# A shorter router chain, and earlier places for the first experts' weights, in a two-layer mixer and mixture-of-experts encoder

## The chip, the cores and the metric

One core of a Trainium2 chip runs the whole program. The metric is device time in microseconds. PE multiplies matrices (PEld is its weight load), DVE (VectorE) and ACT (ScalarE) work on vectors, SP (SyncE) issues the transfers from HBM, and sixteen DMA engines carry them out. POOL only clears a few buffers.

## The reference

The input is 256 tokens of 1,024 features in f32, and there are two layers. A layer has two halves.

- The mixer: RMS norm, one projection to 5,376 columns, sliding-window attention with 8 query and 2 key heads and a sink, a two-direction gated linear recurrence with 4 heads, a gated merge of both, an output projection, and the residual.
- The experts: RMS norm, a router, 32 experts, and the residual. The router is hierarchical: softmax over 4 groups, the best group wins; inside it the best two of 8 experts are taken, with softmax weights normalised over the two and multiplied by the group's probability. Ties go to the lower index. Each expert is `(silu(h @ w_gate) * (h @ w_up)) @ w_down` with matrices of 1024x512, 1024x512 and 512x1024, and its results are added to its tokens with their weights.

A final RMS norm closes the model. Every expert's three matrices are read once per layer, 2 MiB each, so 192 MiB per layer.

## The kernel before, in words

The five engines run programs written out by hand, joined by counted semaphores (`wait(engine, name, layer, count)`). Each engine works strictly in the order of its own program; a wait holds up all that is behind it on that engine, and no other.

**Places for weights.** Weights land in places of 128 x 4096 f32, 2 MiB each. Six of them (0 to 5, `ring`) are a ring for the mixer's weights and then for the experts. Places 6, 7 and 8 (`late0`, `late1`, `gate`) hold mixer values until late in the mixer, place 9 (`ahead`) is for weights alone, and place 10 (`wide`) holds the normalised tokens. `place` (L81) says where load k of expert e goes (k = 0 gate, 1 up, 2 down). From expert 5 on the experts alternate between two sets of three places.

**SyncE's queue.** SyncE issues all weight loads in one fixed order (L421 to L503). Each waits for the place's last reader. `load` (L416) and `wait_used` do that for the ring, `part_in` (L458) for the experts. Its table (L464) gives experts 3 to 7, then a loop takes two experts per turn; from expert 8 on, a gate or up load waits for the gate-and-up product of the expert before last (`gu_mm`), a down load for its down product (`down_mm`). Expert 1's up and down wait for the halves of the output projection (`wout_mm`), expert 3's up for the last logits (`logit_mm`).

**PE and the router.** Behind the mixer, PE's order (L1014 to L1034) interleaves the output projection of the second tile of 128 tokens (`mix_out`, in halves of 512 columns), the transposes of the new tokens (`turn_mixed`), the logits (`logits`, 36 columns) and a few counting products (`places`). VectorE adds the residual (`mixed`), copies the transposed tokens out (`turned_mixed`), forms the inverse root (`inverse_root`, L1428, logarithm and exponential from ScalarE and one Newton step) and chooses the experts (`route`, L1686; one call per tile of tokens). Most VectorE operations there are linked: each waits for the one before it. While VectorE works on the second tile, PE runs three products of 512 columns whose result nobody reads (`stay_warm`, L749).

**An expert.** Every expert has 32 token slots; a loop behind them takes what overflows. VectorE builds a selection matrix (`select`), PE gathers the selected tokens (`gather`, L768), ScalarE copies them out (`rows_out`), PE turns them (`rows_turn`), VectorE applies the gain (`tokens_in`, L1782), PE forms the gate and up products (`gate_up`, L783), ScalarE and VectorE the hidden layer, PE the down product (`down`), and the result is added with its weights (`add_up`). The gather of expert e+1 runs under expert e. Only expert 0 has its gather, copy and turn in the open. Experts 0 to 5 are written out on PE, 6 to 27 loop.

**The softmax.** VectorE's order around the first attention group is: product of unit 3 (`silu_unit`), product of unit 4, then mask, maximum and normalisation of the scores (`sink_max`, `prob_in`). PE turns the normalised scores (L617) between its projection units.

Of the kernel before, what the change touches and what calls it, by code (L numbers as in the profile page):

```python
# [26 lines left out]
ALU = mybir.AluOpType  # L27
# [30 lines left out]
LOOP_E = 6  # L58
# [22 lines left out]
def place(l, e, k):  # L81
# [16 lines left out]

def expert_loads_on(l, s, e_end):

    return sum(place(l, e, k) == s for e in range(e_end) for k in range(3))
# [7 lines left out]
def loads_till(l, e, k):  # L109

    s = place(l, e, k)
    return loads_before(l, s) + mixer_loads(l, s) + expert_loads_on(l, s, e) + 1


def constants():
# [23 lines left out]
    put("falling", np.arange(NE, 0, -1)[None])  # L139
# [4 lines left out]
def layers_program(nc, t):  # L144

    ctx = ExitStack()
    with ctx:
# [116 lines left out]
        gexp = cut(hvf, 680, NT, GROUPS)  # L264
        grid = cut(ogf, 0, MAX_OVER, NE)
# [5 lines left out]
        ss, rs0, rstd, rs1, rs2, ssh = sm(0), sm(2), sm(4), sm(6), sm(28), sm(30)  # L271
# [20 lines left out]
        SPREAD_B = OB[0][:, 0:S]  # L292
        LB = UB
# [74 lines left out]
        def _(sp):  # L368
# [51 lines left out]
            for l in range(DEPTH):  # L420
                for i in range(W_IN_LOADS):  # L421
# [1599 lines left out]
```

How the kernel before makes its waits and increments, by code:

```python
        def wait(eng, name, l, k):  # L338
            s, per = PEV[name]
            eng.wait_ge(s, l * per + k)
# [25 lines left out]
        @block.sync  # L367
# [52 lines left out]
            for l in range(DEPTH):  # L420
                for i in range(W_IN_LOADS):
                    n = min(512, IN_W - 512 * i)
                    dst, src = slot3(slot_of(l, i), KC, n), w_in[l].rearrange("(c p) n -> p c n", p=P)
                    if l == 0 and i == 0:
                        sp.dma_start(dst[:, :, 0:256], src[:, :, 0:256]).then_inc(s_first, 16)
                        sp.dma_start(dst[:, :, 256:n], src[:, :, 256:n]).then_inc(landed[slot_of(l, i)], 16)
                        continue
                    if l == 0 and i == 1:
                        for half in range(2):
                            sp.wait_ge(s_x[half], 16)
                    load(l, i, dst, src[:, :, 512 * i:512 * i + n])
                    if i == RING - 1:
                        if l > 0:
# [49 lines left out]
                    with sp.Fori(0, MAX_OVER) as j:  # L483
                        with sp.If(j < over):
                            e = sp.value_load(ctl[0:1, bass.ds(j + 1, 1)], min_val=0, max_val=NE - 1)
                            for k in range(3):
                                sp.dma_start(*expert_load(l, e, k, place(l, DEPTH_E + 1, k))).then_inc(OV[l]["landed"], 16)
                            sp.wait_ge(OV[l]["down"], j + 1)
                            sp.sem_inc(OV[l]["sp_past"], 1)
                        with sp.Else():
```

## Time and profile before

| | |
|---|---|
| median of 3 runs | 1395.13 us (1391.23 to 1400.14) |
| the profiled execution | 1391.4 us, of which the span is 1389.6 |
| mean granted clock of the profiled execution | 0.962 |
| PE, PEld, DVE, ACT busy | 85%, 53%, 37%, 25% of the span |
| moved from HBM | 465.60 MB, 336 GB/s over the span |

The span holds two layers of about 690 us each. In each some 255 to 260 us are the mixer and the router, and the rest the experts. In the page's 40 slices the DMA engines are near their full rate from the 9th slice to the 21st and from the 29th to the 39th, and well below it in the mixers. Times in the views are microseconds from the span's start; a row of the timeline is one instruction, or several merged, with the idle time of its engine before it and what ended that.

### The profile page before, as it was taken

What the parts mean: (1) busy time and instruction counts of PE and PEld (TensorE: products, weight loads), DVE (VectorE), ACT (ScalarE), POOL (GpSimd) and SP (SyncE); (2) the same over time, 40 slices, a digit from 0 to 9 for tenths busy, and PEclk for the clock granted to TensorE, in tenths of its full rate; (3) what the DMA queues carried; (4) which work ended last, traced back from release to release, by engine and by line L of the source; (5) the groups of instructions that cost most, each with busy time, mean ns of one, the idle gap of its engine ahead of it and who ended that gap; (6) DMA issues with size and microseconds to landing.
All of it is one profiled execution on the core that took longest, in us unless ns stands there. A gap on an engine that the chain in (4) does not pass through costs nothing.

```text
span 1389.6 us, 27173 instructions
## 1 busy us (share of the span) xinstructions
PE 1177.1 (85%) x11398; PEld 740.2 (53%) x11398; DVE 517.1 (37%) x1187; ACT 350.4 (25%) x996; POOL 4.0 (0%) x10
## 2 busy tenths in 40 slices
PE   8999999899777777777799999998986776777785
PEld 7788886444333333334487888854443433333343
DVE  3554443553232322322345535335433232232323
ACT  2437630122111111111124467101211111111112
POOL 0000000000000000000000000000000000000000
PEclk9999999999999999999999999999999999899998
DMA  9923364799999999999994233558999999999996
GB/s 338 324 92 122 122 242 182 308 399 420 428 430 425 429 429 429 425 430 426 415 393 146 93 137 126 225 227 344 416 427 428 428 429 427 428 428 429 427 426 259
DMA packets 69029, 467.62 MB, mean 337 GB/s; under 512 B 15145, under 2 KB 19425, under 8 KB 44130
## 3 DMA queue, kind: packets, MB, share of 16 engines
q1 hardware_dynamic: 68370, 465.61, 82.0%
q8 instruction: 50, 0.82, 0.2%
q10 hardware_dynamic: 592, 1.06, 0.2%
q14 instruction: 17, 0.14, 0.0%
HBM read 465.60 MB, written 1.05 MB: 336 GB/s over the span
## 4 chain that ended last, share of the span: by engine, by line
PE 52%; DMA 36%; DVE 6%; issue 3%; ACT 2%; SPq 1%; ACTq 0%; DVEq 0%
DMA late<-in_w_expert_up 33%; PE score L788 14%; PE unit L580 13%; PE unit L577 7%; PE turn L810 3%; DMA ring<-in_w_expert_up 3%; DVE yaT L1791 3%; PE out L731 2%; PE unit L731 2%; PE score L660 1%; PE score L715 1%; PE unit L703 1%; PE turn L703 1%; PE out L715 1%; PE turn L802 1%
## 5 line engine op out<-in xcount | busy, mean ns | idle before, releaser
L788 PE MATMUL score<-late,qT 128*32 128x256 f32 x1792 | 138.6, 473 | 81.0 <-DMA late<-in_w_expert_up 71.3
L1790 DVE TENSOR_SCALAR yaT<-yaT 64x256 f32<-64x256 f32 x64 | 18.3, 285 | 503.7 <-ACT qT L1272 503.7
L580 PE MATMUL unit<-wide,ring 128*128 128x256 f32 x896 | 199.0, 380 | 0.0
L580 PEld LDWEIGHTS unit<-wide,ring 128*128 128x128 f32 x896 | 168.2, 190 | 24.8 <-issue 3.0
L788 PE MATMUL score<-ring,qT 128*32 128x256 f32 x2176 | 138.6, 407 | 50.5 <-issue 46.6
L788 PEld LDWEIGHTS score<-late,qT 128*32 128x32 f32 x1792 | 68.6, 131 | 149.4 <-issue 126.3
L788 PEld LDWEIGHTS score<-ring,qT 128*32 128x32 f32 x2176 | 81.2, 113 | 104.4 <-issue 68.1
L772 PE MATMUL score<-x,ft 128*32 128x256 f32 x1024 | 130.1, 636 | 0.8 <-DVE ft L1745 0.3
L1271 ACT ACTIVATE yaT<-score 64x256 f32<-64x256 f32 x64 | 24.2, 378 | 402.3 <-PE score L788 402.3
L1791 DVE RECIPROCAL yaT<-yaT 64x256 f32<-64x256 f32 x64 | 111.7, 1745 | 2.2
L577 PE MATMUL unit<-ring,wide 128*128 128x256 f32 x448 | 98.8, 380 | 0.8 <-DMA ring<-in_w_in 0.8
L577 PEld LDWEIGHTS unit<-ring,wide 128*128 128x128 f32 x448 | 84.3, 190 | 12.9 <-DMA ring<-in_w_in 1.0
L810 PE MATMUL turn<-ring,ft 128*32 128x256 f32 x1088 | 66.7, 382 | 9.2 <-ACT ft L1281 5.0
L802 PEld LDWEIGHTS turn<-const,ft 128*128 128x128 f32 x128 | 20.1, 207 | 100.2 <-issue 100.2
L823 PE MATMUL unit<-junk,at_sb 32*128 32x256 f32 x512 | 72.5, 400 | 1.0 <-ACT junk L1327 1.0
L823 PE MATMUL out<-junk,at_sb 32*128 32x256 f32 x512 | 72.5, 400 | 0.0
L802 PE MATMUL turn<-const,ft 128*128 128x128 f32 x128 | 30.5, 320 | 41.1 <-DVE ft L1793 41.0
L810 PE MATMUL turn<-gate,ft 128*32 128x256 f32 x960 | 58.0, 382 | 5.7 <-ACT ft L1281 5.0
L772 PEld LDWEIGHTS score<-x,ft 128*32 128x32 f32 x1024 | 29.0, 118 | 60.3 <-issue 59.7
L1278 ACT ACTIVATE qd<-score 128x256 f32<-128x256 f32 x64 | 24.6, 384 | 139.2 <-PE score L772 139.2
L1302 ACT ACTIVATE junk<-turn 128x256 f32<-128x256 f32 x60 | 23.0, 384 | 128.2 <-PE turn L810 128.2
L810 PEld LDWEIGHTS turn<-ring,ft 128*32 128x32 f32 x1088 | 32.9, 109 | 34.7 <-issue 12.9
(262 smaller groups left out, 1314.8 us busy)
## 6 DMA issues: line engine op xcount, KB each, us to landing
ring<-in_w_expert_gate SPq DMA_DIRECT2D x34, 2048.0 KB, 18.8
ring<-in_w_expert_up SPq DMA_DIRECT2D x34, 2048.0 KB, 23.2
ring<-in_w_expert_down SPq DMA_DIRECT2D x34, 2048.0 KB, 21.5
late<-in_w_expert_gate SPq DMA_DIRECT2D x28, 2048.0 KB, 18.5
late<-in_w_expert_up SPq DMA_DIRECT2D x28, 2048.0 KB, 23.0
gate<-in_w_expert_down SPq DMA_DIRECT2D x28, 2048.0 KB, 23.4
ring<-in_w_in SPq DMA_DIRECT2D x19, 2048.0 KB, 17.9
ring<-in_w_out SPq DMA_DIRECT2D x4, 2048.0 KB, 8.0
```

What stands on the lines that cost most here:

```text
L577: m = pe.matmul(b[:, 256 * a:256 * a + 256], h[:, c, P * a:P * a + P], w[:, c, c0:c0 + 256], start=(c == 0), stop=(c == KC - 1))
L580: m = pe.matmul(b[:, 256 * a:256 * a + 256], w[:, c, c0 + P * a:c0 + P * a + P], h[:, c, :], start=(c == 0), stop=(c == KC - 1))
L703: m = pe.matmul(UA[i][:, 256 * a:256 * a + 256], w[:, c, f:f + P], yaT[:, c, :], start=(c == 0), stop=(c == 3))
L715: m = pe.matmul(UH[i][:, 256 * a:256 * a + 256], w[:, c, f:f + P], yhT[:, c, :], start=(c == 0), stop=(c == 3))
L731: m = pe.matmul(ACC[tt][half][:, :], merged[:, c, P * tt:P * tt + P], w[:, c % 4, 512 * half:512 * half + 512], start=(c == 0), stop=(c == ...
L772: m = pe.matmul(part(GB, 0)[32 * q:32 * q + 32, :], sel[:, b, tt, :], x[:, tt, :].rearrange("p (f c) -> p c f", c=KC)[:, 2 * q:2 * q + 2, ...
L788: m = pe.matmul(part(HB, b)[32 * q:32 * q + 32, :], hs[:, b, c % 2, c // 2, :], (wg, wu)[q // 2][:, c, :].rearrange("p (m j) -> p m j", j= ...
L802: m = pe.transpose(HT_B[:, P * j:P * j + P], hid[:, b, j::2], ident)
L810: m = pe.matmul(part(YB, b)[32 * q:32 * q + 32, :], hidT[:, b, j, 32 * half:32 * half + 32], wd[:, half, j, 256 * q:256 * q + 256], start= ...
L823: return pe.matmul(part(SUMS[q], tt), selT[32 * q:32 * q + 32, b, tt, :], ysb[32 * q:32 * q + 32, b, :], start=start, stop=True, skip_grou ...
L1278: return A(hrow, part(GB, 0), ACT.Copy)
L1791: own(V.reciprocal(g, g))
```

## The change

Five things are edited.

1. Expert loads. Expert 4 ("the fifth") gets its gate and up in two halves each, the first pair behind half of expert 0's gate-and-up product (`gu_half`), the second behind the whole. Expert 7 ("the eighth") takes the places of expert 3 for gate and up. The table of experts 3 to 7 has a new order, and experts 8 and 9 are written out on SyncE, the loop starting at 10. Experts 6 and 7 are written out on PE.
2. Expert 0. Its gate and up are loaded by row blocks of 128, and its tokens are gathered turned: PE multiplies blocks of the tokens by the selection (`first_tokens`), so that ScalarE's copy and the transposes fall away for it.
3. The output projection of the second tile's last 512 columns runs as two quarters with accumulators of their own, each with its own add, square, transposes and copy.
4. The router's choice uses VectorE's Max (the eight largest of a row) twice instead of three maxima with tie breaks, with a key that is 1/64-scaled for values equal to the second best and larger for the best. The Newton steps are an operation or two shorter, and the roots read their sums directly on ScalarE.
5. Order: the first `sink_max` goes ahead of the product of unit 4; half of an attention up-projection goes behind the last recurrence output; the three dummy products become one each of 512, 128 and 256 columns at three points.

The diff, cut to its core:

```diff
-LOOP_E = 6
+TURN_AT = ((0, 0), (0, 4), (1, 0), (1, 4), (1, 6))
+MIXED = ((0, 0, 4), (0, 4, 8), (1, 0, 4), (1, 4, 6), (1, 6, 8))
+LOOP_E = 8
...
         return (3 * a, 3 * a + 1, 3 * b + 2)[k]
+    if e == LOOP_E - 1:
+        return (AHEAD, WIDE, 3 * b + 2)[k]
     return ((6, 7, 3 * a + 2), (3 * b, 3 * b + 1, 8))[e % 2][k]
...
-    put("falling", np.arange(NE, 0, -1)[None])
+    put("falling", np.arange(NE, 0, -1)[None] / 64.0)
...
+                if first:
+                    return slot3(s, KC, FE), w[l, e, :, :].rearrange("(c p) f -> p c f", c=KC)
                 return slot3(s, KC, FE), w[l, e, :, :].rearrange("(p c) f -> p c f", c=KC)
...
-                    wait(sp, "wout_mm", l, n - W_IN_LOADS - 1)
+                    wait(sp, "wout_mm", l, (1, 3)[n - W_IN_LOADS - 2])
...
-                for e, k, used in ((3, 1, ("logit_mm", NT)), (4, 0, ("gu_mm", 1)), (4, 1, ("gu_mm", 1)), (3, 2, ("down_mm", 1)),
-                                   (4, 2, ("down_mm", 2)), (5, 0, ("gu_mm", 2)), (5, 1, ("gu_mm", 2)), (5, 2, ("down_mm", 3)),
-                                   (6, 0, ("gu_mm", 3)), (6, 1, ("gu_mm", 3)), (6, 2, ("down_mm", 4)),
-                                   (7, 0, ("gu_mm", 6)), (7, 1, ("gu_mm", 6)), (7, 2, ("down_mm", 6))):
+                part_in(DEPTH_E, 1, WIDE, ("logit_mm", NT))
+                for half, used in ((0, "gu_half"), (1, "gu_mm")):
+                    wait(sp, used, l, 1)
+                    for k in range(2):
+                        s = place(l, DEPTH_E + 1, k)
+                        d, src = expert_load(l, DEPTH_E + 1, k, s)
+                        sp.dma_start(d[:, 4 * half:4 * half + 4, :], src[:, 4 * half:4 * half + 4, :]).then_inc(landed[s], 16)
+                for e, k, used in ((3, 2, ("down_mm", 1)), (5, 0, ("gu_mm", 2)), (5, 1, ("gu_mm", 2)), (4, 2, ("down_mm", 2)),
+                                   (6, 0, ("gu_mm", 3)), (6, 1, ("gu_mm", 3)), (5, 2, ("down_mm", 3)), (7, 0, ("gu_mm", 4)),
+                                   (7, 1, ("gu_mm", 4)), (6, 2, ("down_mm", 4)), (7, 2, ("down_mm", 5))):
                     part_in(e, k, place(l, e, k), used)
+                for e in range(LOOP_E, LOOP_E + 2):
+                    for k in range(3):
+                        part_in(e, k, place(l, e, k), ("down_mm" if k == 2 else "gu_mm", e - 1))
...
+            def mix_quarters(l, quarters, chunks):
+                for c in chunks:
+                    w = slot3(slot_of(l, W_IN_LOADS + 2 + c // 4), 4, D)
+                    for q in quarters:
+                        m = pe.matmul(LAST_Q[q - 2], merged[:, c, P:2 * P], w[:, c % 4, 256 * q:256 * q + 256],
+                                      start=(c == 0), stop=(c == KC - 1))
+                    if c in (3, KC - 1):
+                        inc(m, "wout_mm")
...
+            def first_tokens(tt):
+                for c in range(KC):
+                    at = P * (c % 2) + SLOTS * (c // 2)
+                    m = pe.matmul(part(GB, 1)[:, at:at + SLOTS], x[:, tt, P * c:P * c + P],
+                                  sel[:, 0, tt, :], start=(tt == 0 and c == 0), stop=(tt == NT - 1), skip_group_check=True)
+                return m
...
-                mix_out(l, 1, (1,), range(4))
-                turn_mixed(l, (2,))
-                mix_out(l, 1, (1,), range(4, 6))
+                mix_quarters(l, (2, 3), range(4))
+                turn_mixed(l, 2)
+                mix_quarters(l, (2,), range(4, 6))
                 places(l, 0)
-                mix_out(l, 1, (1,), range(6, KC))
+                mix_quarters(l, (2,), range(6, KC))
+                mix_quarters(l, (3,), range(4, 6))
                 logits(l, 1, range(4))
-                turn_mixed(l, (3,))
-                logits(l, 1, range(4, KC))
-                stay_warm(l)
+                turn_mixed(l, 3)
+                mix_quarters(l, (3,), range(6, KC))
+                logits(l, 1, range(4, 6))
+                turn_mixed(l, 4)
+                logits(l, 1, range(6, KC))
                 wait(pe, "sel_first", l, 1)
-                gather(0, range(1))
+                first_tokens(0)
+                stay_warm(512)
                 places(l, 1)
+                stay_warm(128)
                 wait(pe, "sel_in", l, 1)
-                inc(gather(0, range(1, NT)), "gather_mm")
-                wait(pe, "rows_in", l, 1)
-                inc(rows_turn(), "rows_turned")
+                inc(first_tokens(1), "gather_mm")
+                stay_warm(256)
...
+            def mixed_quarter(l, q):
+                wait(dve, "wout_mm", l, q)
+                xs = x[:, 1, 256 * q:256 * q + 256]
+                inc(V.tensor_tensor(xs, xs, LAST_Q[q - 2], ALU.add), "x_mixed")
...
-                link(V.tensor_reduce(t1, mt, AX_X, ALU.max))
-                tv, c = last_tie(tt, mt, t1, NE)
-                link(V.tensor_scalar(one_m1, tv, c, None, ALU.is_equal))
-                link(V.scalar_tensor_tensor(out=mt, in0=one_m1, scalar=NEG, in1=mt, op0=ALU.mult, op1=ALU.add))
-                link(V.tensor_reduce(t2, mt, AX_X, ALU.max))
-                tv, c = last_tie(tt, mt, t2, NE)
-                inc(V.scalar_tensor_tensor(out=one_m, in0=tv, scalar=c, in1=one_m1, op0=ALU.is_equal, op1=ALU.add), "mask_in")
+                link(V.max(best[:, tt, :], mt))
+                link(V.scalar_tensor_tensor(out=key, in0=mt, scalar=t2, in1=C("falling"), op0=ALU.is_ge, op1=ALU.mult))
+                link(V.scalar_tensor_tensor(out=key, in0=mt, scalar=t2, in1=key, op0=ALU.is_gt, op1=ALU.add))
+                link(V.max(keys[:, tt, :], key))
+                inc(V.tensor_scalar(one_m, key, keys[:, tt, 1:2], None, ALU.is_ge), "mask_in")
...
                 silu_unit(l, 3)
+                sink_max(l, 0)
                 silu_unit(l, 4)
-                sink_max(l, 0)
...
-                wait(dve, "rows_turned", l, 1)
-                inc(tokens_in(l, 0), "hs_in")
+                wait(dve, "gather_mm", l, 1)
+                inc(first_tokens_in(l), "hs_in")
```

`first_tokens_in` is `tokens_in` with the gains laid out for the row blocks; `turn_mixed` and `turned_mixed` take one entry of `MIXED` (tile, first and last chunk) each; `gate_up` signals `gu_half` after half of expert 0's chunks.

## Rows read from the trace of the kernel before

**Rows 1.** The chain that ended last, by line, from the page.

```profile
DMA late<-in_w_expert_up 33%; PE score L788 14%; PE unit L580 13%; PE unit L577 7%; PE turn L810 3%; DMA ring<-in_w_expert_up 3%; DVE yaT L1791 3%; PE out L731 2%; PE unit L731 2%; PE score L660 1%; PE score L715 1%; PE unit L703 1%; PE turn L703 1%; PE out L715 1%; PE turn L802 1%
```

**Rows 2.** Windows: us; PE, PEld, DVE, ACT, POOL busy; clock; DMA share; GB/s.

```profile
245.25:328.58 83.33, 75.63 (x920) 38.63 (x918) 41.12 (x117) 15.60 (x48) 0.00 (x0) 0.98 0.92 373
932.09:1014.18 82.09, 74.12 (x920) 38.26 (x918) 41.22 (x117) 15.62 (x48) 0.00 (x0) 1.00 0.94 378
340.00:600.00 260.00, 191.23 (x2386) 94.83 (x2382) 76.42 (x162) 38.40 (x106) 0.00 (x0) 0.93 1.01 428
951.30:957.30 6.00, 4.21 (x46) 1.83 (x50) 4.21 (x9) 1.80 (x5) 0.00 (x0) 1.00 0.88 306
```

**Rows 3.** Timeline of SyncE's queue, layer 1: start us, us, engine, line, transfer.

```profile
932.09 0.33 SPq L418 DMA_DIRECT2D ring<-in_w_expert_up  x1
...
951.30 0.33 SPq L462 DMA_DIRECT2D ring<-in_w_expert_gate  x1
...
958.06 10.71 SPq L462 DMA_DIRECT2D ring<-in_w_expert_down  x2
968.82 0.43 SPq L462 DMA_DIRECT2D ring<-in_w_expert_gate  x1
...
1014.18 0.37 SPq L462 DMA_DIRECT2D late<-in_w_expert_gate  x1
```

**Rows 4.** Timeline of PE, layer 1, first logits to expert 0's product.

```profile
926.67 1.87 PE L744 MATMUL unit<-wr,wide 128*128 128x36 f32 x16
...
938.73 1.08 PE L744 MATMUL unit<-wr,wide 128*128 128x36 f32 x8 [0.85 <-DVE wide L1513]
...
944.64 1.10 PE L772 MATMUL score<-x,ft 128*32 128x256 f32 x8 [0.17 <-DVE ft L1745]
...
947.37 3.88 PE L788 MATMUL score<-ring,qT 128*32 128x256 f32 x64 [0.68 <-DVE qT L1783]
```

**Rows 5.** Windows: DMA rate with half loads, and with runs of 2 KB.

```profile
680.00:688.00 8.00, 6.15 (x98) 3.46 (x98) 2.95 (x6) 1.43 (x4) 0.00 (x0) 1.00 0.98 410
692.00:704.00 12.00, 10.76 (x70) 8.89 (x67) 4.48 (x12) 5.26 (x14) 1.88 (x3) 1.00 1.05 387
```

**Rows 6.** Timeline of PE, layer 1's first softmax groups; idle before, releaser.

```profile
733.74 1.13 PE L607 MATMUL score<-late,qT 64*128 64x256 f32 x8
...
743.15 1.09 PE L617 MATMUL turn<-const,gate 128*128 128x128 f32 x8 [1.18 <-DVE gate L1578]
...
753.36 1.10 PE L617 MATMUL turn<-const,gate 128*128 128x128 f32 x8
```

**Rows 7.** Timeline of DVE, the same stretch.

```profile
735.89 0.69 DVE L1591 TENSOR_TENSOR qd<-qd,unit 128x512 f32<-128x512 f32 x1 [7.67 <-ACT qd L1061]
...
751.35 1.14 DVE L1578 TENSOR_SCALAR gate<-gate,small 128x256 f32<-128x256 f32 x4
```

**Rows 8.** Timeline of DVE, layer 1's second router tile.

```profile
941.34 0.19 DVE L1699 TENSOR_REDUCE small<-hv 128x1 f32<-128x32 f32 x1
...
943.31 0.25 DVE L1705 SCALAR_TENSOR_TENSOR hv<-hv,small 128x32 f32<-128x32 f32 x1
...
946.80 0.42 DVE L1783 TENSOR_TENSOR qT<-score,gains 128x256 f32<-128x256 f32 x1 [0.81 <-PE score L780]
```

**Rows 9.** Costliest groups, from the page: the experts' reciprocals.

```profile
L1791 DVE RECIPROCAL yaT<-yaT 64x256 f32<-64x256 f32 x64 | 111.7, 1745 | 2.2
```

**Rows 10.** Timeline of PE, layer 0, last logits to expert 0's product.

```profile
251.89 1.19 PE L744 MATMUL unit<-wr,wide 128*128 128x36 f32 x8 [0.85 <-DVE wide L1513]
...
262.04 3.85 PE L788 MATMUL score<-ring,qT 128*32 128x256 f32 x64 [0.68 <-DVE qT L1783]
```

**Rows 11.** Windows: granted clock in layer 0's router and behind a wait.

```profile
252.00:256.00 4.00, 4.00 (x12) 2.38 (x13) 3.00 (x16) 0.00 (x0) 0.00 (x0) 0.59 0.97 367
612.00:616.00 4.00, 4.00 (x56) 1.98 (x52) 0.00 (x0) 0.00 (x0) 0.00 (x0) 0.68 1.05 446
```

**Rows 12.** Timeline of PE, a gate-and-up product behind a wait for DMA.

```profile
611.10 5.43 PE L788 MATMUL score<-late,qT 128*32 128x256 f32 x64 [2.66 <-DMA late<-in_w_expert_up]
```

More of the change, by code:

```diff
@@ L96, in mixer_loads, with pieces @@
     return sum(slot_of(l, n) == s for n in range(MIX_LOADS)) if s < RING else 0
+def pieces(e, k):
+    return 2 if e == DEPTH_E + 1 and k < 2 else 1
 def expert_loads_on(l, s, e_end):
-    return sum(place(l, e, k) == s for e in range(e_end) for k in range(3))
+    return sum(pieces(e, k) for e in range(e_end) for k in range(3) if place(l, e, k) == s)
 def loads_before(l, s):
@@ L447, in _ @@
                 for g, k in ((0, 0), (0, 1), (2, 0), (2, 1), (0, 2), (1, 0), (2, 2), (1, 1), (1, 2)):
-                    d, src = expert_load(l, g, k, place(l, g, k))
+                    d, src = expert_load(l, g, k, place(l, g, k), first=(g == 0))
                     if g < 2:
@@ L691, in y_turn, with up_attn @@
                 inc(m, "y_turned")
-            def up_attn(l, i):
+            def up_attn(l, i, halves=range(2)):
                 if i == 0:
@@ L699, in up_attn @@
                 w = slot3(slot_of(l, W_IN_LOADS), 4, D)
-                for a in range(2):
+                for a in halves:
                     f = P * (2 * i + a)
@@ L747, in logits, with stay_warm @@
                         inc(m, "logit_mm")
-            def stay_warm(l):
-                wait(pe, "x_mixed", l, 3)
-                for _ in range(3):
-                    pe.matmul(OB[1][:, :], ident, const[:, 0:512], start=True, stop=True)
+            def stay_warm(n):
+                pe.matmul(OB[1][:, 0:n], ident, const[:, 0:n], start=True, stop=True)
             def places(l, tt):
@@ L790, in gate_up @@
                                       start=(c == 0), stop=(c == KC - 1))
+                    if half and c == KC // 2 - 1:
+                        inc(m, "gu_half")
                 return m
@@ L882, in expert @@
                     wait(pe, "fin_in", 0, 1)
-                inc(gate_up(b, s), "gu_mm")
+                inc(gate_up(b, s, half=first), "gu_mm")
                 wait(pe, "selw_in", l, e + 1)
@@ L1431, in inverse_root @@
                 if k == 5:
-                    wait(dve, "squares", l, 4)
-                    link(V.scalar_tensor_tensor(out=v, in0=ssh[:, 1:2], scalar=1.0 / n, in1=rs0[:, 0:1], op0=ALU.mult,
-                                                op1=ALU.add))
+                    link(V.tensor_scalar(v, rs0[:, 0:1], -0.5, None, ALU.mult))
+                    wait(dve, "squares", l, 5)
+                    link(V.scalar_tensor_tensor(out=v, in0=ssh[:, 2:3], scalar=-0.5 / n, in1=v, op0=ALU.mult, op1=ALU.add))
                 else:
@@ L1847, in expert @@
                 if not last:
-                    wait(dve, "rows_turned", l, e + 2)
+                    wait(dve, "rows_turned", l, e + 1)
                     if not first:
```

149 lines of the change are left out of this document (83 added, 66 removed).

## The prediction, made before the changed kernel was run

> **What bounds the kernel now.** I read the chain first, then the DMA rate by stretch, then SyncE's queue, then the two engines around the router. The chain names waits for an expert's up matrix (`w_expert_up`) as its largest item, 33% and 3% of the span, and every other item is a few products of PE [rows 1]. From 340 to 600 us the DMA engines move 428 GB/s without a break [rows 2]. An expert is three loads of 2 MiB, 2.097 MB each, so one load is 2.097/428 = 4.90 us of work and one expert 14.7. PE needs less: expert 0's gate-and-up product starts at 947.37 and takes 3.88, and expert 6's ends when (8,0) below goes out, at 1014.18, so the six steps between took (66.8 − 3.9)/6 = 10.5 each [rows 3, 4]. So the expert stage ends when the engines have moved its bytes, and PE matters only where it frees a place too late and the engines run dry.
>
> That happens at the start of the stage. Write (e,k) for expert e's load k: 0 gate, 1 up, 2 down. The stream opens with (1,1), at 245.25 in layer 0 and 932.09 in layer 1, and sixteen loads, 33.55 MB, lie between that and the issue of (8,0) at 328.58 and 1014.18. In these stretches the mean was 373 and 378 GB/s, so 31.08 and 31.03 MB had moved when (8,0) was issued [rows 2]. At 428 GB/s the stretches hold 35.67 and 35.13 MB; the shortfall is 10.7 and 9.6 us of idle engines. SyncE's rows show where. (4,0) goes out at 951.30, when expert 0's product ends, while the three loads before it were over at 932.09 + 1.75 + 14.7 = 948.5 at the earliest. (5,0) goes out at 968.82, right behind a down load that waited for expert 1's down product, though its own place was free from 947.37 + 10.5 + 3.9 = 961.8 on [rows 3, 4]. The 1.75 is my figure for the time from an issue on an empty queue to full rate: the six microseconds from 951.30 on had a mean of 306 GB/s, and 6 × (1 − 306/428) = 1.7 [rows 2].
>
> **The change, part by part.**
>
> 1. *Order and places of the loads.* When (8,0) goes out in the old kernel the engines still have 33.55 − 31.08 = 2.47 MB or 5.8 us of work in layer 0, 2.52 MB or 5.9 us in layer 1. A new load needs 1.75 of that, so 4.0 and 4.1 us of backlog are surplus: they are the earlier idle time, pushed into this point. The edits take that idle time away. The fifth expert's gate and up go out in halves from the middle of expert 0's product. (5,0), (5,1), (6,0), (6,1) move ahead of the down loads that blocked them. (7,0), (7,1) wait for expert 3's product instead of expert 5's, two experts or 21 us sooner. Then the engines have all sixteen loads done at 933.8 + 78.4 = 1012.2, 1013.5 with what is left of the first gap (half a product at 946.1 + 1.9, and 1.75, against 948.5), and wait for (8,0), whose condition (expert 6's product) is the same as before. So part 1 is worth those 4.0 + 4.1 = 8.1 us, plus whatever PE's own path to that product gains, microsecond for microsecond. Late next: (8,0) itself, whose bytes start at 1012.9 + 1.75 = 1014.7, 1.2 us after the queue is dry. The down loads that are moved back cost nothing: (6,2) is now the 15th load, over by about 1009, before expert 6's gate-and-up product ends at 1012.9, and its down product comes behind that. (1,2) now waits for the very last quarter of the mixer's output, about 1 us later than now, behind 4.9 us of (1,1): at most 0.5 idle, lost in the dry time ahead of (8,0). Expert 0's two loads in row blocks run in 2 KB pieces; loads in such pieces moved 387 GB/s [rows 5], so 1 us more for both, hidden: they stand ahead of (1,1) in the queue, which the product at 947.37 finds long landed [rows 3, 4]. That 1 us is the price if the cover goes.
>
>  The halves are 1 MiB each. The rows show the last expert's down, which already comes in two such halves, inside a stretch at 410 GB/s [rows 5], so I charge nothing. The Trainium skill, DMA: Bandwidth & Descriptors, section Bandwidth, speaks against halving: its rule is to batch to a MiB or more, and its table has 341 GB/s at 1 MB. By that the four halves are an estimated 2.5 us longer per layer, some 1.2 of it in the dry time, and the sum below would be about 2.6 smaller.
>
> 2. *A product of VectorE behind the first softmax.* PE stood 1.18 us at 743.15 for the first normalised scores [rows 6]. VectorE's first max followed a product that waited until 735.89 for ScalarE [rows 7], and the scores were done at 733.74 + 1.13 = 734.87 [rows 6]. Put first, the max starts some 1.6 us sooner and the wait is gone. The next group's scores, done at 751.35 + 1.14 = 752.49 [rows 7], hang on a later unit and do not move; PE, which now comes at 753.36 − 1.18 = 752.18, waits 0.3. Net 0.85 per layer, 1.7 in all: it moves the opening of the stream too. Ends: 0 and 1.18.
>
> 3. *The router's path, from the last logits to expert 0.* Four pieces, in layer 1. (a) Quarters instead of halves for the last product: gone are PE's 0.85 wait before the last logits [rows 4] and half of the last add, copy and square; new is that two chunks of product come behind half the logits. I take 0.1 gained, with ends of plus and minus 0.85. (b) The choice of two experts: the old tail runs from 941.34 to 943.31 + 0.25, nine linked operations, 2.22 us [rows 8]. New are two Max operations, two like the one at 943.31 (0.29 with its link) and one of 0.25. A Max over 32 columns I price like the maximum at 941.34, 0.23 with its link: 1.29 in all, 0.95 saved. Ends: reciprocals take 1745 ns for 256 columns [rows 9], by that rate 0.22 plus 0.15 for a Max, which leaves 0.65; a Max of a 0.15 operation gives 1.1. (c) Gathering turned: the second half was 8 passes from 944.64 and, by way of ScalarE and two transposes, VectorE at 946.80 [rows 4, 8], 2.16 us. New are 16 short passes, as the logits at 926.67, 1.87 [rows 4], and 0.1 to VectorE: 0.2 saved. If the passes went at the pace of the old gather (1.10 for 8) it would be 0.1 lost. (d) Shorter Newton steps, roots without VectorE's mean, the attention half moved before the last output: PE's products of units and up-projections lie over them; 0.2 per linked operation if not. Sum 0.1 + 0.95 + 0.2 = 1.25 in layer 1.
>
>  In layer 0 the same path was 1.51 longer: 251.89 to 262.04 against 938.73 to 947.37 [rows 4, 10], with a granted clock of 0.59 between 252 and 256 [rows 11], i.e. at the 1.2 GHz level after a stretch of short passes and a wait. The new path has fewer long dummy products (512, 128 and 256 columns for three of 512), so I leave the fall in layer 0 where it was, at the same price: 1.25 there too.
>
> Sum: 8.1 + 1.7 + 2.5 = 12.3 us. The profiled execution took 1391.4 (span 1389.6 and 1.8 around it), 3.7 below the median of the runs shown; it becomes 1379.1, and the median 1395.13 becomes 1382.8. I say 1382.
>
> **Rivals.**
>
> - *The clock holds at 2.4 GHz in both layers*: layer 0 gives back its 1.51, 1381.3. For: no such fall in layer 1. Against: the new path is thinner in long products.
> - *The clock falls in both layers and is still low in expert 0's product.* A product at the low level took 5.43 us, with 0.68 granted behind a wait of 2.66 [rows 11, 12], against 3.88, so 1.55; 16 gathering passes at half pace are 1.9 more; the dummy columns come 1.5 late. Layer 1 loses 5.0, layer 0 3.4 beyond its present fall: 12.3 − 8.4 = 3.9 left, 1391. The Trainium skill, TensorE: Matmul & The Clock Gate, Part 1, says that the throttled clock is the default and that activity releases it; thin gathering passes would then count against the change. The fall of layer 0 agrees, layer 1, with the same instructions and no fall, does not.
> - *The engines never run dry*: PE reaches expert 6 early enough, or a load starts faster behind a queue that still drains. Then all idle time but the opening 1.75 is won, 8.9 + 7.8 + 1.7 = 18.4: 1376.7. It needs 4.9 and 3.7 us from the router instead of 1.25.
> - *Slower: the low clock stays through the eight experts that PE paces.* Their products alone add 8 × 1.55 per layer, 24.8 with both, on top of the 8.4: 12.3 − 33.2, so 1416. It decides from three slow products in all on (3.9/1.55 = 2.5). Against: the mean over layer 0's whole stretch was 0.98, 83 × 0.02 = 1.7 us lacking, and the fall in 252 to 256 alone is 4 × 0.41 = 1.6 of that [rows 2, 11].
> - *The halves move more slowly*: if the second pair paid a start of 1.75 of its own, 0.55 of it in each layer would outlast the dry time, 1383.9. Against: it is issued 1.9 us behind a pair that holds 4.9 us of work, so the queue is not empty.
> - *The router is not shorter*: Max costs several times a maximum and (a) is at its bad end; 1.25 becomes −0.5 in each layer, 1386.3.
>
> **How the numbers follow.** Forecast 0.40, clock held 0.15, clock fallen in both 0.16, never dry 0.10, router not shorter 0.09, slow halves 0.05, slower 0.05. The three runs shown spread over 9 us, so each case is some 3 us wide either way. The range 1374 to 1391 takes in never dry, clock held, forecast, halves, router and half of fallen, and leaves out 0.15 or so. Over 1% (1381.2; about what a measurement can tell) is never dry whole (0.10), nearly half of clock held (0.07), 0.4 of the forecast (0.16): 0.33. Slower by over 1%: 0.05. The rest, 0.62, is within.
>
> **What would show it.** Right: (4,0) issued in the middle of expert 0's product and in two pieces; no dip of the rate but one of about 1 us before (4,0) and one before (8,0); (8,0) to the opening of the stream about 1.25 us shorter than the 82.09 of layer 1; the 1.18 at L617 replaced by 0.3 one group later; VectorE's choice tail near 1.3. Wrong: a granted clock near 0.5 from the logits into expert 0's product, a Max over 0.4, rates under 400 at the halves, or a second dry stretch behind (8,0).

## The result, and the profile after

The changed kernel took 1389.28 us (median of 15 runs, 1383.99 to 1395.30), the kernel before 1395.13 in runs taken beside them: ratio 0.9954, 95% interval 0.9936 to 0.9972, so 6.4 us faster with 3.9 to 8.9. Forecast were 1382 and a gain of 12.3. It is a gain, and about half of the one forecast. The profiled execution took 1389.4 (span 1387.6), only 2.0 less than that of before, which stood 3.7 below its own median.

Windows of the changed kernel: the stretch from the stream's opening to the issue of (8,0) in both layers, as in [rows 2], then the router and expert 0 (columns: us; busy PE, PEld, DVE, ACT, POOL; granted clock; DMA share; GB/s).

```profile
244.41:330.76 86.35, 80.18 (x941) 45.03 (x940) 40.36 (x112) 15.02 (x45) 0.00 (x0) 0.92 0.94 388
930.69:1017.18 86.49, 80.00 (x941) 45.29 (x940) 40.38 (x112) 15.02 (x45) 0.00 (x0) 0.92 0.94 387
256.00:260.00 4.00, 4.00 (x21) 4.00 (x20) 1.29 (x7) 0.00 (x0) 0.00 (x0) 0.50 0.97 414
940.00:944.00 4.00, 4.00 (x16) 3.03 (x16) 2.90 (x15) 0.39 (x3) 0.00 (x0) 0.54 1.03 434
944.00:948.00 4.00, 4.00 (x22) 3.05 (x25) 1.35 (x5) 0.00 (x0) 0.00 (x0) 0.50 0.87 373
948.00:952.00 4.00, 4.00 (x52) 1.90 (x48) 0.00 (x0) 0.00 (x0) 0.00 (x0) 0.68 0.14 25
956.00:960.00 4.00, 3.22 (x28) 1.67 (x32) 1.81 (x7) 0.28 (x1) 0.00 (x0) 0.68 1.01 426
```

The opening comes at 244.41 and 930.69, 0.84 and 1.40 earlier than in [rows 2]. But the stretch to (8,0) is 86.4 and 86.5 us where it was 83.3 and 82.1, although the engines were busier on the way: 388 and 387 GB/s for 373 and 378. PE came later, not the loads. Its clock is at half of full speed, the 1.2 GHz level, from 940 to 950 and again from 957 to 960, and likewise in layer 0. In [rows 11] the window from 252 to 256 had 0.59, and [rows 2] have 1.00 over all of layer 1's stretch.

PE's timeline for layer 1, the turned gathering to expert 0's down product:

```profile
938.00 1.95 PE L812 MATMUL score<-ft,x 128*128 128x32 f32 x16
939.78 1.52 PE L784 MATMUL out<-const 128*128 128x512 f32 x2
...
942.90 3.46 PE L812 MATMUL score<-ft,x 128*128 128x32 f32 x16
...
947.31 5.35 PE L827 MATMUL score<-ring,qT 128*32 128x256 f32 x64
...
957.48 3.56 PE L851 MATMUL turn<-ring,ft 128*32 128x256 f32 x32
```

The same sixteen 32-column passes take 1.95 at 938.00 and 3.46 at 942.90. Expert 0's product takes 5.35 where [rows 4] have 3.88, and starts 16.62 behind the opening where it was 15.28 there and 14.0 was forecast. Expert 0's down takes 3.56; at full clock it is 1.93. SyncE's queue shows what waits for that:

```profile
930.69 0.33 SPq L433 DMA_DIRECT2D ring<-in_w_expert_up  x1
...
950.90 0.33 SPq L487 DMA_DIRECT2D ring<-in_w_expert_gate  x1
...
952.72 0.33 SPq L487 DMA_DIRECT2D ring<-in_w_expert_gate  x1
...
1017.18 0.33 SPq L477 DMA_DIRECT2D late<-in_w_expert_gate  x1
```

The halves of (4,0) go out at 950.90 and 952.72, in the middle and at the end of a product that now runs to 952.7. The three loads before them were done by 930.69 + 1.75 + 14.7 = 947, an estimate with the prediction's terms, and the 25 GB/s of the window from 948 to 952 is the gap that the halves were to close.

The steps that don't hang on the clock came out. VectorE's choice tail of layer 1 starts at 939.71 and ends at 940.98, 1.27 us, against 2.22 in [rows 8] and 1.29 forecast:

```profile
939.71 0.20 DVE L1762 MAX8 hv<-hv 128x8 f32<-128x32 f32 x1
...
940.51 0.20 DVE L1767 MAX8 hv<-hv 128x8 f32<-128x32 f32 x1
940.74 0.24 DVE L1768 TENSOR_SCALAR hv<-hv 128x32 f32<-128x32 f32 x1
```

A Max over 32 columns is 0.20. PE's waits for the softmax (us in total, times, longest) are 0.5 per layer, one group later, where [rows 6] have 1.18; 0.3 was forecast:

```profile
PE turn L642 <- DVE gate L1641: 1.0, 2, 0.5
```

### The profile page after: what moved, and what is told of

It reads as the page before. It is cut to its first block, busy times and chain, and to the rows that moved or that the text cites. A ratio compares the mean times of both kernels' runs of the same rounds, so it can differ in the third digit from the quotient of the medians.

```text
span 1387.6 us, 27195 instructions
## 1 busy us (share of the span) xinstructions
PE 1184.3 (85%) x11458; PEld 755.1 (54%) x11458; DVE 512.4 (37%) x1161; ACT 350.1 (25%) x998; POOL 4.0 (0%) x10
## 3 DMA queue, kind: packets, MB, share of 16 engines
HBM read 465.60 MB, written 1.05 MB: 336 GB/s over the span
## 4 chain that ended last, share of the span: by engine, by line
PE 56%; DMA 31%; DVE 7%; issue 3%; ACT 2%; SPq 1%; ACTq 0%; DVEq 0%
DMA late<-in_w_expert_up 29%; PE score L827 15%; PE unit L605 13%; PE unit L602 7%; PE turn L851 4%; DVE yaT L1858 3%; PE unit L757 2%; DMA ring<-in_w_expert_up 1%; PE score L685 1%; PE score L741 1%; PE unit L728 1%; PE turn L728 1%; PE out L741 1%; PE out L757 1%; PE turn L843 1%
## 5 line engine op out<-in xcount | busy, mean ns | idle before, releaser
L827 PE MATMUL score<-ring,qT 128*32 128x256 f32 x2048 | 129.9, 404 | 40.5 <-issue 38.6
L803 PE MATMUL score<-x,ft 128*32 128x256 f32 x992 | 126.0, 637 | 6.4 <-issue 6.4
L827 PEld LDWEIGHTS score<-ring,qT 128*32 128x32 f32 x2048 | 74.1, 112 | 94.4 <-issue 59.6
L851 PE MATMUL turn<-ring,ft 128*32 128x256 f32 x1152 | 72.9, 396 | 6.9 <-ACT ft L1332 4.5
L851 PE MATMUL turn<-gate,ft 128*32 128x256 f32 x896 | 54.2, 382 | 3.7
```

Of the source, the lines that this page charges most:

```text
L803: m = pe.matmul(part(GB, 0)[32 * q:32 * q + 32, :], sel[:, b, tt, :], x[:, tt, :].rearrange("p (f c) -> p c f", c=KC)[:, 2 * q:2 * q + 2, ...
L827: m = pe.matmul(part(HB, b)[32 * q:32 * q + 32, :], hs[:, b, c % 2, c // 2, :], (wg, wu)[q // 2][:, c, :].rearrange("p (m j) -> p m j", j= ...
L851: m = pe.matmul(part(YB, b)[32 * q:32 * q + 32, :], hidT[:, b, j, 32 * half:32 * half + 32], wd[:, half, j, 256 * q:256 * q + 256], start= ...
```

## The experiments

Two theories went to the chip. **Clock theory**: the thin gathering lets PE's clock fall, and the slow passes and the two slow products of expert 0 take the gain back. **Load theory**: the new order of the loads is itself worth little. The table gives what the profiled execution of each run shows for layer 0 / layer 1: expert 0's gate-and-up and down products, the time from the opening to (8,0), from the opening to the end of the stage (layer 1's first transposes; PE's last row), and PE's idle time, put down to nothing in the trace, within expert 28, the first behind PE's loop over the experts (waits ahead of an expert's gate-and-up product are left out).

| run | product | down | (8,0) | stage | waits behind the loop |
|---|---|---|---|---|---|
| before | 3.9 / 3.9 | 1.9 / 1.9 | 83.3 / 82.1 | 449.3 / 446.7 | 1.8 / 0.3 |
| after | 5.5 / 5.4 | 3.6 / 3.6 | 86.4 / 86.5 | 449.5 / 446.8 | 6.3 / 0.2 |
| e1_warm | 3.8 / 3.8 | 3.0 / 3.6 | 84.5 / 85.1 | 446.6 / 445.4 | 3.5 / 0 |
| e2_loads | 3.9 / 3.8 | 1.9 / 3.6 | 81.7 / 83.5 | 443.8 / 449.0 | 3.0 / 5.8 |
| e3_rest | 5.1 / 4.6 | 1.9 / 1.9 | 84.6 / 84.8 | 453.3 / 454.3 | 4.8 / 3.0 |
| e4_rows | 5.4 / 3.8 | 3.6 / 1.9 | 83.8 / 80.8 | 446.2 / 445.6 | 4.6 / 2.5 |
| e5_thin | 5.7 / 6.0 | 3.5 / 3.1 | 85.6 / 86.1 | 451.3 / 455.0 | 1.7 / 0 |
| e6_sink | 3.8 / 3.9 | 1.9 / 1.9 | 81.8 / 83.6 | 447.8 / 449.3 | 2.0 / 2.1 |
| e7_fill | 3.9 / 3.9 | 1.9 / 1.9 | 80.6 / 80.7 | 447.5 / 442.5 | 6.4 / 0.2 |
| e8_cols | 4.8 / 5.0 | 1.9 / 1.9 | 82.3 / 82.4 | 449.2 / 443.5 | 6.5 / 0.2 |
| e9_loop10 | 3.8 / 3.9 | 1.9 / 1.9 | 80.5 / 81.3 | 443.7 / 443.9 | 2.6 / 2.3 |
| e10_loop12 | 3.9 / 3.9 | 1.9 / 1.9 | 80.6 / 83.4 | 444.7 / 450.4 | 1.6 / 4.3 |
| e11_loop16 | 3.9 / 3.9 | 1.9 / 1.9 | 80.6 / 80.7 | 445.5 / 444.3 | 1.0 / 1.1 |
| e12_whole | 3.9 / 3.8 | 1.9 / 1.9 | 80.6 / 80.7 | 446.1 / 446.8 | 3.0 / 1.3 |

**e1_warm: more dummy columns around the turned gathering.**

```diff
-first_tokens(0); stay_warm(512); places(l, 1); stay_warm(128)
+stay_warm(512); first_tokens(0); stay_warm(512); places(l, 1); stay_warm(512)
-first_tokens(1); stay_warm(256)
+first_tokens(1, warm=256)   # 256 columns behind each quarter but the last
+stay_warm(512)
```

> The changed kernel with more dummy columns around the turned gathering: 512 ahead of the first 16 passes, 512 behind the places instead of 128, 256 after every fourth pass... of the second 16 (three times), 512 instead of 256 at the end. Clock theory (the thin passes let the granted clock fall, and the slow passes, expert 0's slow product and its slow down product take back the gain): granted clock 1.00 from the logits to expert 0's product in both layers, that product 3.9 us instead of 5.35, its down 1.9 instead of 3.56, (8,0) some 3.7 us nearer to the opening of the stream than the 86.4 of the changed kernel, since the added columns lie on the path with 2.3; time about 1382. Load theory (the new order of the loads is worth little by itself, the low clock lies beside transfers): no gain, 1389 to 1391.

Measured: 1384.24, ratio 0.9922 (0.9902 to 0.9943). Windows of the router and of expert 0, layer 0 and layer 1:

```profile
252.00:260.00 8.00, 8.00 (x51) 6.41 (x50) 4.71 (x24) 0.39 (x3) 0.00 (x0) 1.00 0.98 414
260.00:268.00 8.00, 7.46 (x89) 3.12 (x87) 3.31 (x7) 1.52 (x4) 0.00 (x0) 1.00 0.67 249
936.00:944.00 8.00, 8.00 (x51) 6.53 (x50) 4.26 (x23) 0.39 (x3) 0.00 (x0) 1.00 1.00 424
944.00:952.00 8.00, 6.86 (x84) 2.65 (x82) 3.79 (x9) 1.52 (x4) 0.00 (x0) 1.00 0.66 252
```

The clock is whole up to the end of the product, which takes 3.83, and the time goes as the clock theory has it, though columns were added to the path. (The 256 columns stand behind each quarter of the sixteen passes but the last.) The down product is still slow, at a second fall that the expectation did not count: behind an idle wait of 1.65 the granted clock is 0.50 from 272 to 274 and from 954 to 956. So (8,0) is 1.9 and 1.4 nearer, not 3.7.

**e2_loads: the order, places and halves of the loads alone, on the kernel before.** The edit is the change's own hunks for `place`, `pieces`, SyncE's list and the half product, with `LOOP_E = 8`.

> The kernel before with the order, the places and the halves of the loads alone. Clock theory: PE's path stays as before, (8,0) goes out 83.3 and 82.1 us after the opening, now on a queue that has just run dry, and the 4.0 and 4.1 us of surplus backlog are gone: 1395.1 - 8.1 = 1387. Load theory: the stream is not dry there, or the halves are slow; 1391 to 1394, with a rate under 400 GB/s behind the halves.

Measured: 1389.00, ratio 0.9953 (0.9939 to 0.9968), 2.0 short of the clock theory. The router keeps its clock in both layers:

```profile
252.00:260.00 8.00, 7.10 (x38) 3.21 (x38) 5.82 (x32) 0.77 (x4) 0.00 (x0) 1.00 0.97 384
934.00:944.00 10.00, 8.53 (x71) 4.04 (x74) 6.60 (x33) 0.77 (x4) 0.00 (x0) 1.00 0.93 393
```

PE's rows, layer 1:

```profile
942.07 3.84 PE L806 MATMUL score<-ring,qT 128*32 128x256 f32 x64 [0.68 <-DVE qT L1803]
...
950.72 3.62 PE L830 MATMUL turn<-ring,ft 128*32 128x256 f32 x32
```

In layer 0, with product and down at full speed, the stage is 443.8: 5.5 less than before, of which 1.5 is the slow clock that layer 0 of before had and this execution has not, so the loads are worth 4.0 there, the 4.0 forecast. In layer 1 the down product ran at the low level and the stage is 2.3 longer, with this behind PE's loop:

```profile
1331.38 2.05 PE L790 MATMUL score<-x,ft 128*32 128x256 f32 x16 [5.83 <-issue]
```

**e3_rest: the change with the old order of the loads.** The reverse of e2: `LOOP_E = 6`, whole loads, the old list.

> The changed kernel with the order, places and whole loads of the kernel before; all else of the change stays. Clock theory: expert 0's product ends 1.4 us (layer 0) and 2.9 us (layer 1) later behind the opening than before, so that (4,0) and the stream are late by that, against 1.7 won in the mixers: 1395.1 - 1.7 + 4.3 = 1397.7, slower than before. Load theory: the low clock costs nothing, 1393.

Measured: 1398.85, ratio 1.0032 (1.0010 to 1.0055). All that the change does to VectorE and PE makes the kernel slower without the loads. The slow product (5.1 and 4.6) is only a part of it: in the profiled execution, itself 3.2 above the median, (8,0) comes 1.3 and 2.8 later than before and the rest of the stage takes 2.8 and 4.8 longer, with the longer waits behind the loop (4.8 and 3.0 for 1.8 and 0.3) in it. Apart, the loads are some 6.5 us faster (4.5 to 8.5) and the rest, with the mixers' 1.7 in it, some 4.5 slower (1.4 to 7.7); their sum and the change's own 6.4 are no further apart than these intervals allow.

**e4_rows: the change with expert 0 gathered as before.**

```diff
-first_tokens(0); stay_warm(512); places(l, 1); stay_warm(128)
+stay_warm(512); stay_warm(512); gather(0, range(1)); places(l, 1); stay_warm(128)
-first_tokens(1); stay_warm(256)
+gather(0, range(1, NT)); wait(rows_in); rows_turn()
```

ScalarE's copy and VectorE's gain for expert 0 and the layout of its two loads go back with it. Ahead of the second gathering stand 2 x 512 and 128 dummy columns, where the change has 512 and 128 and then 256 behind it, so two things differ at once.

> The changed kernel with expert 0 gathered as before (256-column passes, ScalarE's copy, two transposes) and 2 x 512 dummy columns ahead of it. Clock theory: the clock holds through the router in layer 1 at least, expert 0's product takes 3.9 there, and all the rest of the change comes through: about 1383 (1381 if it holds in both layers). Load theory: 1389, as the changed kernel.

Measured: 1383.18, ratio 0.9911 (0.9882 to 0.9940). PE, layer 1:

```profile
941.84 3.84 PE L827 MATMUL score<-ring,qT 128*32 128x256 f32 x64 [0.68 <-DVE qT L1849]
...
950.51 1.93 PE L851 MATMUL turn<-ring,ft 128*32 128x256 f32 x32
```

Here the clock held, the product starts 14.16 behind the opening and (8,0) follows at 80.8. In layer 0 it fell (5.4 and 3.6), and (8,0) is 3.0 later.

**e5_thin: the kernel before with one dummy product of 512 columns instead of three.**

> The kernel before with one dummy product of 512 columns behind the last logits instead of three; nothing else. Clock theory: fewer columns alone let the clock fall in both layers, expert 0's product takes 5.4 in both (3.85 and 3.88 before) and starts about 1.5 later in layer 1; the stream of loads behind it is late by that: 1395 + 3 = 1398. If the columns do not matter to the clock: 1394 to 1395.

Measured: 1397.86, ratio 1.0011 (0.9994 to 1.0027), so the time alone does not tell it from no change. The trace does; layer 1:

```profile
949.51 5.95 PE L788 MATMUL score<-ring,qT 128*32 128x256 f32 x64 [0.68 <-DVE qT L1783]
...
960.26 3.12 PE L810 MATMUL turn<-ring,ft 128*32 128x256 f32 x32
```

Without any turned gathering the product takes 5.95 and the down 3.12, and both layers are alike. With one dummy product in place of three, and nothing else changed, this execution loses the clock into expert 0's product.

**e6_sink: the kernel before with VectorE's swap alone.**

> The kernel before with the one swap in VectorE's order (the first maximum of the softmax ahead of the fifth unit's product). Prediction's step 2: PE's wait of 1.18 becomes 0.3 one group later, 0.85 per layer, both layers: 1395.1 - 1.7 = 1393.4. Rival: the mixer's end hangs on another wait, no change: the opening of the stream stays at 245.25.

Measured: 1394.12, ratio 0.9988 (0.9968 to 1.0007): in line with 1.7, and not told apart from nothing. In the trace PE's two softmax waits are 0.5 each:

```profile
PE turn L617 <- DVE gate L1578: 1.0, 2, 0.5
```

From layer 1's first transposes to the opening it takes 929.31 − 692.57 = 236.7 where it took 237.6: 0.85. And this run has the router of before, instruction for instruction; its windows, two of layer 0 and one of layer 1:

```profile
252.00:256.00 4.00, 4.00 (x19) 1.50 (x18) 3.09 (x16) 0.00 (x0) 0.00 (x0) 1.00 0.92 375
256.00:262.00 6.00, 4.53 (x56) 2.56 (x56) 3.49 (x17) 0.77 (x4) 0.00 (x0) 1.00 0.97 414
936.00:942.00 6.00, 6.00 (x22) 2.65 (x22) 3.98 (x21) 0.39 (x3) 0.00 (x0) 0.72 0.97 385
```

Here the clock holds in layer 0 and falls in layer 1, the reverse of [rows 11] and [rows 4].

**e7_fill: e4_rows with dummy columns in waits that PE has anyway.**

```diff
 turn_mixed(l, 4)
+stay_warm(256)
 logits(l, 1, range(6, KC))
 ...
 gather(0, range(1, NT))
+stay_warm(256)
 wait(rows_in); rows_turn()
+stay_warm(256); stay_warm(128)
 ... # expert 0, ahead of the wait for its hidden rows
+stay_warm(512); stay_warm(256)
```

> The run e4_rows with dummy columns in the waits that PE has anyway: 256 ahead of the last two logits' chunks, 256 behind the second gathering, 384 behind the two transposes, and 768 while expert 0's product goes through VectorE. Clock theory: 1.00 from the logits to expert 1 in both layers, expert 0's product 3.85 and its down 1.93 in both, (8,0) 80.8 behind the opening in both layers (83.8 and 80.8 in e4_rows): 3.0 us less at the start of layer 0's stage; 1380, or as much as e4_rows (1383) where the end of the stage is paced by PE and not by the loads.

Measured: 1384.73, ratio 0.9921 (0.9902 to 0.9940). Windows of layer 0 and layer 1:

```profile
252.00:256.00 4.00, 3.96 (x22) 1.78 (x22) 3.17 (x17) 0.44 (x4) 0.00 (x0) 1.00 0.93 381
256.00:260.00 4.00, 3.98 (x37) 2.25 (x40) 3.02 (x14) 0.38 (x1) 0.00 (x0) 1.00 1.01 434
940.00:944.00 4.00, 3.98 (x35) 2.35 (x38) 2.96 (x14) 0.57 (x4) 0.00 (x0) 1.00 1.04 442
944.00:948.00 4.00, 4.00 (x66) 2.35 (x62) 0.23 (x2) 0.61 (x2) 0.00 (x0) 1.00 0.85 309
```

The clock is whole in both layers and (8,0) stands at 80.6 and 80.7, 0.2 at most from the 80.8 expected. The 3.2 us so won in layer 0 against e4_rows did not reach the time, as the second reading of the expectation allowed. Behind layer 0's loop PE stood still:

```profile
648.19 2.05 PE L803 MATMUL score<-x,ft 128*32 128x256 f32 x16 [6.40 <-issue]
```

If the rest of a stage took as long as before, layer 1 would have begun at 325.6 + 1.75 + 360.1 = 687.5 (360.1 is the time that the kernel before took from the first bytes of (8,0) to layer 1's first transposes: 694.50 − 328.58 − 5.8). It began at 692.51.

**e8_cols: the change with one more 512 columns, both ahead of the first sixteen passes.**

> The changed kernel with one more dummy product of 512 columns, both ahead of the first 16 turned passes: 2 x 512, 128 and 256, as many ahead of the second gathering as in e4_rows. It puts 0.9 us on the path at 2.4 GHz. If the number of dummy columns decides: the clock holds or falls in one layer at most, product 3.85, (8,0) near 81.7, time 1381 to 1384. If the 32-column passes decide: the clock falls behind them in both layers, product 5.4, (8,0) 86 or more, 1389.

Measured: 1386.37, ratio 0.9927 (0.9905 to 0.9949), between the two cases. Layer 0, layer 1:

```profile
252.00:258.00 6.00, 6.00 (x44) 4.98 (x42) 4.53 (x23) 0.39 (x3) 0.00 (x0) 1.00 0.96 407
258.00:262.00 4.00, 4.00 (x34) 2.02 (x37) 1.35 (x5) 0.00 (x0) 0.00 (x0) 0.57 0.90 383
936.00:944.00 8.00, 7.34 (x52) 5.97 (x51) 5.86 (x29) 1.40 (x7) 0.00 (x0) 1.00 1.01 397
944.00:948.00 4.00, 4.00 (x36) 1.89 (x38) 1.35 (x5) 0.00 (x0) 0.00 (x0) 0.57 0.85 365
```

The clock outlasts the first sixteen passes and falls behind the second sixteen, for three to four microseconds instead of ten, in both layers. So neither reading is whole: the added columns shortened the slow stretch and did not take it away.

**e9_loop10, e10_loop12, e11_loop16: e7_fill with PE's loop over the experts begun later.** The work is the same; PE's instructions behind the loop only stand elsewhere.

```diff
-for e in range(LOOP_E): expert(...)
-with pe.Fori(0, (OVER_E - LOOP_E) // 2) as i: ...
+for e in range(PE_LOOP): expert(...)      # 10, 12 or 16
+with pe.Fori(0, (OVER_E - PE_LOOP) // 2) as i: ...
```

> The run e7_fill with two more experts ahead of PE's loop (the loop begins at expert 10 instead of 8): the same work in the same order, PE's instructions behind the loop stand elsewhere. Instruction theory: the wait of PE at the end of its loop, put down to nothing in the trace (6.40 in layer 0 and 0.2 in layer 1 of e7_fill; 1.8 and 0.3 in the kernel before), ends 2.5 to 2.9 us behind a packet of the queue of kind instruction, and goes with where these instructions stand: it changes here, and the time with it, by at most the 5.0 + 1.3 us by which the two stages of e7_fill end later than (8,0) + the time that the rest of a stage takes in the kernel before: 1378 to 1385. Rival: the wait belongs to the loads or to the work (the last experts are paced by PE): it stays 6.4, time 1384.7.

> As e9_loop10 with PE's loop beginning at expert 12. Instruction theory: another wait at the end of the loop in either layer; time 1378 where both are below 2 us, 1385 or more where one is 6. Rival: 6.4 again and 1384.7.

> As e9_loop10 with PE's loop beginning at expert 16. Instruction theory: another wait at the end of the loop in either layer; time 1378 where both are below 2 us, 1385 or more where one is 6. Rival: 6.4 again and 1384.7.

Measured: 1380.95, ratio 0.9906 (0.9880 to 0.9932); 1388.65, ratio 0.9966 (0.9941 to 0.9992); 1382.96, ratio 0.9914 (0.9889 to 0.9939). The wait behind the loop, in layer 0 of e9_loop10 and in layer 1 of e10_loop12:

```profile
643.98 2.03 PE L804 MATMUL score<-x,ft 128*32 128x256 f32 x16 [2.57 <-issue]
```

```profile
1329.49 2.04 PE L804 MATMUL score<-x,ft 128*32 128x256 f32 x13 [4.33 <-issue]
```

The wait moved with the code, from 6.4 and 0.2 to 2.6 and 2.3, 1.6 and 4.3, 1.0 and 1.1, and the rival fell. Its size alone does not give the time: e11_loop16 has the shortest waits and is not the fastest, and in e10_loop12 (8,0) is already 2.6 late in layer 1 at full clock. PE's rows place that loss in the products of experts 4 to 6, written out in all these runs. They take 4.20, 4.90 and 5.05 where e11_loop16 has 3.83 to 3.85, and the last two break off in the middle with no releaser:

```profile
1007.80 1.55 PE L828 MATMUL score<-late,qT 128*32 128x256 f32 x20 [0.62 <-issue]
```

Why they do stays open. e9_loop10 beats both kernels; the windows of its first stretches, to set beside [rows 2]:

```profile
244.59:325.12 80.53, 76.25 (x939) 41.12 (x938) 40.40 (x112) 15.40 (x46) 0.00 (x0) 1.00 0.99 409
925.02:1006.35 81.33, 76.88 (x939) 41.06 (x938) 40.41 (x112) 15.40 (x46) 0.00 (x0) 1.00 0.99 408
```

**e12_whole: e9_loop10 with the fifth expert's gate and up whole, behind expert 0's product.**

> The run e9_loop10 with the fifth expert's gate and up as whole loads behind expert 0's product instead of halves from its middle. Prediction's step 1: (4,0) goes out 1.9 us later, 18.0 behind the opening, the engines are dry 1.9 longer there and have the sixteen loads done at 83.5 instead of 81.6 behind the opening, against 82.3 at which the first bytes of (8,0) can come: 1.2 us per layer, 1381.0 + 2.4 = 1383.4. If halves move more slowly than whole loads, or the engines are not dry there: 1381 or less.

Measured: 1383.50, ratio 0.9902 (0.9874 to 0.9930). The ratios of e9_loop10 and of this run do not differ, so the times do not settle it. The traces: two windows of e9_loop10, then the same of e12_whole.

```profile
262.00:264.00 2.00, 2.00 (x26) 0.73 (x22) 0.52 (x2) 1.14 (x3) 0.00 (x0) 1.00 0.88 311
264.00:266.00 2.00, 2.00 (x11) 0.68 (x4) 1.93 (x3) 0.38 (x1) 0.00 (x0) 1.00 1.00 418
```

```profile
262.00:264.00 2.00, 2.00 (x29) 0.82 (x22) 0.20 (x1) 0.96 (x3) 0.00 (x0) 1.00 0.32 82
264.00:266.00 2.00, 2.00 (x14) 0.64 (x7) 1.93 (x3) 0.57 (x2) 0.00 (x0) 1.00 0.88 229
```

With halves the rate dips to 311 and is back; whole, it is 82 and 229. So the halves do close a gap. In these two executions the stages are 2.5 and 2.9 longer without halves, where 1.2 was expected; in layer 0 the rest lies at the stage's end (its last down comes 2.3 late instead of 0.6). But the one of e12_whole is 3.1 above its own median and that of e9_loop10 is at its, so what the halves are worth in time is not shown.

## Why the forecast missed

**The step that failed** is the last paragraph of part 3: "I leave the fall in layer 0 where it was, at the same price". The rival "the clock falls in both layers and is still low in expert 0's product" took its place: the clock fell in layer 1 too, and in both layers it was still low in the product and low again in the down. Priced by e7_fill, which has the old gathering and more dummy columns at full clock, the fall costs 86.4 − 80.7 = 5.7 us per layer on the way to (8,0): in layer 1, 2.5 until the product starts (16.62 against 14.16), 1.5 in it, and 1.6 in the down product. The rival's own sum left the down out. Against the forecast, 83.3 and 82.1 less 1.25 each, (8,0) came 4.3 and 5.7 later. With the 1.3 lost behind the loop (below) that takes some 11 off the 12.3, and the two profiled executions do lie only 2.0 apart; the medians lie 5.9 apart.

The argument that made this rival unlikely was layer 1 of the old trace, "the same instructions and no fall". e6_sink shows what it was worth: the same instructions fell in layer 1 and not in layer 0, and e2_loads fell in neither router. With the old router one execution does not tell where the next will fall, and the change took away columns there. The Trainium skill, TensorE: Matmul & The Clock Gate, Part 1, has the throttled clock as the default and says that what the gate watches does not start anew with a kernel, so that the number of slow passes of one kernel varies from run to run. The executions here, one each of three kernels with the same router, agree (before: layer 0 fell; e6_sink: layer 1; e2_loads: none). The spread goes with the clock as well: of the 15 runs of the changed kernel the four fastest (1384.0 to 1385.1) have mean clocks of 0.957 to 0.961, the four slowest (1390.5 to 1395.3) 0.951 to 0.953.

**Part 1** held. Forecast 4.0 and 4.1, measured 4.0 in layer 0 of e2_loads. In the changed kernel the time from the issue of (8,0) to the end of the stage is 2.8 and 4.3 shorter than before, the first with 1.3 lost behind the loop. There the new order is what carries the late PE path: e3_rest, with that path and the old order, is slower than before. The halves do not move slowly: e9_loop10's rate while they move is 418. The figure of the Trainium skill (DMA: Bandwidth & Descriptors, Bandwidth), 341 GB/s for 1 MB, by which they would have cost an estimated 2.5 per layer, does not show here, in a queue that still holds loads.

**Part 2** held: the wait left is 0.5, not 0.3, but the 0.85 is what e6_sink shows for layer 1; its time alone does not tell the gain from none.

**Part 3**, at full clock, held: 15.28 to 14.16 in e4_rows is 1.12; (a) and (b), which that run has, were put at 1.05. What the turned gathering alone is worth at full clock was not measured, since no run had it there without dummy columns on its path.

**What was left out.** The sum let every microsecond at (8,0) reach the end. It does not where PE stands still behind its loop, and no term of the sum had such a loss: the changed kernel lost 1.3 there in layer 0 (332.5 + 360.1 = 692.6, and layer 1 began at 693.92), e7_fill 5.0; e2_loads lost 5.1 in layer 1, 1375.78 against 1010.28 + 1.75 + 358.7, where 358.7 is 1378.79 − 1014.18 − 5.9 from the kernel before. With the clock held and that wait smaller, in e9_loop10, the gain is 1393.77 − 1380.95 = 12.8. That it is near the 12.3 is in part luck: that run has the old gathering and other dummy columns, and still loses time behind the loop.

## What to carry to other kernels

Where a change makes PE's work thinner, price its next long product at both clock levels; one trace with no fall is weak evidence that there will be none, so look at every layer and at several runs. A path that is shortened by some tenths of a microsecond can cost several through the clock, and dummy columns in waits that PE has anyway (e7_fill) bought it back at no price on the path, though not yet in the time. When loads come earlier, look at the far end of the stage too: the next limit here was a place behind PE's loop where PE stood still.

## What the runs showed that was not expected

PE stands still behind its loop over the experts for 0 to 6.5 us, depending on where the code lies. It is not at the loop's exit: PE has by then done the product of expert 28, the first behind the loop, and the adding up behind it. Between that and the late gathering its program has only `overflow`, a branch past the code for overflowing tokens, and waits that the trace does not name; in e10_loop12 the pause falls inside that gathering, behind three of its sixteen passes. In the changed kernel, layer 0 (PE's product of expert 28 and the gathering, with the idle time before it; then the packets, MB and share of one queue from 649.0 to 649.5):

```profile
638.87 5.44 PE L827 MATMUL score<-late,qT 128*32 128x256 f32 x64 [4.11 <-issue]
...
652.01 2.05 PE L803 MATMUL score<-x,ft 128*32 128x256 f32 x16 [6.25 <-issue]
```

```profile
q8 instruction: 1, 0.02, 12.8%
```

One 16 KB packet of the queue of kind instruction moves at 649.0 to 649.5, 3.3 us after PE's last pass, between packets of the loads, and PE goes on at 652.01. In e2_loads, layer 1, such a packet moves at 1328.5 and PE goes on at 1331.38; from e7_fill to e11_loop16 the wait changes with the place of the code alone. The Trainium skill, Runtime: NRT & Kernel Launch, Instruction fetch mechanics, says that instructions come in 16 KiB blocks and that a taken branch to code outside the blocks at hand breaks the prefetch; the packet's size and place, behind the branch in `overflow`, agree. That the wait is this fetch, and that the fetch queues behind the loads, is likely from the packet and the 3.3 us; no run leaves out the branch, so it is not shown.
